# Modulation products of a hybrid decoder step: two segments with 512 moving columns, head chunks as split fp32r products

## Chip, cores and metric

One core of one Trainium2 chip runs the whole step. The metric is the device time in microseconds (us) of one execution; a kernel's figure is the median of its runs.

## What is computed

One decoder layer over 1024 prompt rows and 8 x 8 sample rows, model width 1024. Only the first part matters here: `mod` holds six segments of 1024 values for each of nine conditioning vectors (one prompt, eight samples), and each is used as a shift, scale or gate.

```
mod = jax.nn.silu(c) @ w_ada[l] + b_ada[l]
sh1, sc1, g1, sh2, sc2, g2 = jnp.split(mod, 6, axis=-1)
h = _rmsnorm(x, norm1_w[l]) * (1.0 + sc1[:, None]) + sh1[:, None]
mix, nc, ns = _mixer(h, conv_state[l], gla_state[l], w_in[l], ...)   # 4 gated-linear-attention heads
x = x + g1[:, None] * mix
h = _rmsnorm(x, norm2_w[l]) * (1.0 + sc2[:, None]) + sh2[:, None]
ffn = _moe(h, ...)                                                    # 64 experts
x = x + g2[:, None] * ffn
```

## The kernel before

The work is written by hand, engine by engine, with semaphores; nothing reorders it. Each engine runs its own list, so an instruction that waits holds back all that stands behind it on its engine. SP and POOL issue the transfers.

**Stage 1** (`stage1`) loads x, normalizes and transposes it into `hT`, computes the first two segments of `mod` (`SH1`, `SC1`), scales `hT` with them and splits it into a rounded fp32r part `h_hi` and the rest `h_lo` (ACT copies, DVE subtracts). The two segments are 16 pieces of 128 columns of `w_ada`. Each comes into one of four `slab` buffers and is the stationary operand; the moving operand is `cact`, silu(c) with nine columns (L306). An fp32 product is recorded as two weight loads and two matmuls, so the 16 x 8 products are 256 records. DVE adds the bias (L389); scaling, splitting and the small product `zT` follow.

**Stage 2** (`stage2`) is a loop over four heads. A head runs a gate product `wgk` (L628), then eleven products of 72 fp32r matmuls each (L611), numbered n, over a weight block that ACT has rounded (L731) and DVE has subtracted (L814), and a product for v (L647). Products 5 to 10 have the steps of the attention recurrence between them (`events`), handed between PE, DVE and ACT. The other four segments of `mod` are spread over the heads: eight chunks of 128 columns a head, 32 in all. PE computes a chunk in `claim(n)` just ahead of products n = 1, 2, 3, 4, 6, 7, 9 and 10, again as fp32 with nine moving columns (L621); SP loads the next chunk into the single buffer `wa` once the last one is used.

At the start of stage 2 POOL writes zeros and fill values to several DRAM buffers. The zeros come from a buffer `zero` that shares its place with `wa`, so SP waits for those writes (semaphore `blanks`) before its first load. That wait stands ahead of the load of `wgk` as well.

**Late stages** hold the output projections, the second norm, routing and the experts. The change doesn't touch them.

Of the kernel before, what the change touches and what calls it, by code (L numbers as in the profile page):

```python
# [23 lines left out]
ALU = mybir.AluOpType  # L24
# [7 lines left out]
P = 128  # L32
# [28 lines left out]
V_ADA, V_N1, V_N2, V_CONV, V_BGK, V_GNW, V_END = 0, 48, 56, 64, 88, 92, 94  # L61
SH1, SC1, G1, SH2, SC2, G2 = range(6)
# [86 lines left out]
def build(nc, a, o):  # L149
    ctx = ExitStack()  # L150
    with ctx:
        early = []

        def sem(name):
            early.append(nc.alloc_semaphore(name))
            return early[-1]

        def maker(stack):
            return lambda name, shape, dt=F32: stack.enter_context(nc.sbuf_tensor(name, shape, dt))

# [24 lines left out]
        g.h2_d, g.x1_d, g.tok_d, g.acc_d, g.mod_d = h2_d, x1_d, tok_d, acc_d, mod_d  # L185
        g.ident, g.ones, g.eps = ident, ones, eps
        g.lastT = sb("lastT", [P, KD, 18])
        modrw = sb("modrw", [P, KD * E])
        g.mod = modrw[:, 0:6 * KD * (NB + 1)].rearrange("p (j b) -> p j b", b=NB + 1)
        g.rw = modrw[:].rearrange("p (k e) -> p k e", k=KD)  # L190
        g.dense = Region(nc, ctx, "dense", 3 * KD * T)
        g.hT = g.dense.tile("hT", 0, [KD, T])
        g.hx = [g.dense.tile(f"h_{x}", (1 + i) * KD * T, [KD, T], F32R) for i, x in enumerate(("hi", "lo"))]

        with ExitStack() as front:
            sf = maker(front)
            g.stT = sf("stT", [P, KD, 16])
            g.vec = sf("vec", [P, V_END])
            g.amp = sf("amp", [P, KD, NB + 1])
            g.cact = sf("cact", [P, KD, NB + 1])  # L200
            g.wz = sf("wz", [P, KD, RANK])
            g.wz_s = [sf(f"wz_{x}", [P, KD, RANK], F32R) for x in ("hi", "lo")]
# [12 lines left out]
def stage1(g):  # L215
# [4 lines left out]
    NTT, NADA, R = NT + 1, 2 * KD, 4  # L220
    with ExitStack() as st:
# [6 lines left out]
        slab = [sb(f"slab{i}", [P, KD, P]) for i in range(R)]  # L228
# [10 lines left out]
        ada_in = [sem(f"f_adain{i}") for i in range(R)]  # L239
# [18 lines left out]
        def _(sp):  # L258
# [15 lines left out]
            for j in range(NADA):  # L274
                if j >= R:
                    sp.wait_ge(ada_mm, j - R + 1)
                sp.dma_start(slab[j % R][:], w_ada[:, :, j * P:(j + 1) * P]).then_inc(ada_in[j % R], 16)
                if j == NADA // 2:
                    sp.dma_start(g.wz[:], w_in[:, :, C_Z:C_Z + RANK]).then_inc(wz_in, 16)
                    for i, c in enumerate((C_Q, C_K)):  # L280
                        sp.dma_start(g.wr[i][:], w_in[:, :, c:c + P]).then_inc(q_in[i], 16)

        @blk.tensor
        def _(pe):
# [17 lines left out]
            pe.wait_ge(cact_ready, 1)  # L302
            for j in range(NADA):
                pe.wait_ge(ada_in[j % R], 16 * (j // R + 1))
# [3 lines left out]
                mm.then_inc(ada_mm, 1)  # L308
            pe.wait_ge(x_copied, NTT)
# [13 lines left out]
        def _(act):  # L323
# [3 lines left out]
            for t in range(NTT):  # L327
# [28 lines left out]
        def _(dve):  # L356
# [27 lines left out]
            for i in range(2):  # L384
                dve.wait_ge(w_hi, i + 2)
                V.tensor_tensor(g.ws[i][1][:], g.wr[i][:], g.ws[i][0][:].bitcast(F32), ALU.subtract).then_inc(w_lo, 1)
            dve.wait_ge(vec_ready, 2)
            dve.wait_ge(ada_mm, NADA)
            V.tensor_tensor(g.mod[:, 0:NADA, :], g.side[1][:, 0:NADA * (NB + 1)].rearrange("p (j b) -> p j b", b=NB + 1),  # L389
                            g.vec[:, V_ADA:V_ADA + NADA].unsqueeze(2).to_broadcast([P, NADA, NB + 1]), ALU.add).then_inc(mod_ready, 1)  # L390
# [46 lines left out]
def stage2(g):  # L437
# [8 lines left out]
    with ExitStack() as st:  # L446
# [11 lines left out]
        km = sb("km", [TS, NB, DK])  # L458
# [8 lines left out]
        once = Region(nc, st, "once", D)  # L467
        zero = once.tile("zero", 0, [D // 2])
        fill = once.tile("fill", D // 2, [B_, 2])
        wa = once.tile("wa", 0, [KD, P])  # L470
        w_ada = a["w_ada"][0].rearrange("(k p) f -> p k f", p=P)
        ada_in, ada_mm, mod2 = sem("wa_in"), sem("wa_mm"), sem("mod2")
        ADA = {1: 0, 2: 1, 3: 2, 4: 3, 6: 4, 7: 5, 9: 6, 10: 7}
        NADA = len(ADA)
# [95 lines left out]
        def _(sp):  # L570
# [31 lines left out]
        def _(pe):  # L602
# [119 lines left out]
        def _(act):  # L722
# [10 lines left out]
            with act.Fori(0, HEADS) as h:  # L733
# [33 lines left out]
                for e, (slot, t) in enumerate(((1, t1), (0, t2))):  # L767
                    product(3 + e)
# [5 lines left out]
                for kind, x, y in events:  # L774
                    if kind == "block" and x % 3 == 0:
# [25 lines left out]
        def _(dve):  # L801
# [6 lines left out]
            with dve.Fori(0, HEADS) as h:  # L808
                ch.loop(h, 12)
# [15 lines left out]
                def modulation(n):  # L825
                    at = h * NADA + (2 * KD + ADA[n])
                    V.tensor_scalar(g.mod[:, bass.ds(at, 1), :].rearrange("p j b -> p (j b)"), g.acc[n % 2][:, 2, 320:320 + NB + 1],
                                    g.vec[:, bass.ds(at + V_ADA, 1)], None, ALU.add)

                dve.wait_ge(s_kept, h + 1)  # L830
# [11 lines left out]
                x.then_inc(d_ready, 1)  # L842
                product(1)
# [5 lines left out]
                block(2)  # L849
                product(2)  # L850
# [11 lines left out]
                for e, (slot, t) in enumerate(((1, t1), (0, t2))):  # L862
                    dve.wait_ge(sig_ready, h * 2 + e + 1)
# [25 lines left out]
                V.tensor_tensor(km[:], kendT[0:TS, NT:NT + 1, :].to_broadcast([TS, NB, DK]),  # L889
# [31 lines left out]
                for kind, x, y in events:  # L921
# [5 lines left out]
                    slot = n % 2  # L927
                    if x % 3 == 0:
# [1286 lines left out]
```

## Time and profile before

| | us |
|---|---|
| median of 3 runs (lowest, highest) | 2759.99 (2757.27, 2761.72) |
| the profiled execution: its own time, its span | 2756.39, 2754.8 |
| busy in the span: PE, weight loads, DVE, ACT, POOL | 2480.0, 2200.8, 1300.9, 978.7, 451.7 |
| mean granted clock of PE | 0.930 of 2.4 GHz |

PE is TensorE, DVE VectorE, ACT ScalarE, POOL GpSimd. A row of the timeline gives start, duration, engine, line, operation, operands, count, and in brackets how long the engine sat idle before it and what ended that (PEld is PE's weight loads, SPq SP's queue). The granted clock has two levels, 1.0 (2.4 GHz) and 0.5 (1.2 GHz); a mean between them says how much of the stretch stood at either.

### The profile page before, as it was taken

What the parts mean: (1) busy time and instruction counts of PE and PEld (TensorE: products, weight loads), DVE (VectorE), ACT (ScalarE), POOL (GpSimd) and SP (SyncE); (2) the same over time, 40 slices, a digit from 0 to 9 for tenths busy, and PEclk for the clock granted to TensorE, in tenths of its full rate; (3) what the DMA queues carried; (4) which work ended last, traced back from release to release, by engine and by line L of the source; (5) the groups of instructions that cost most, each with busy time, mean ns of one, the idle gap of its engine ahead of it and who ended that gap; (6) DMA issues with size and microseconds to landing.
All of it is one profiled execution on the core that took longest, in us unless ns stands there. A gap on an engine that the chain in (4) does not pass through costs nothing.

```text
span 2754.8 us, 40363 instructions
## 1 busy us (share of the span) xinstructions
PE 2480.0 (90%) x13490; PEld 2200.8 (80%) x13491; DVE 1300.9 (47%) x1711; ACT 978.7 (36%) x1125; POOL 451.7 (16%) x342
## 2 busy tenths in 40 slices
PE   7499979989989994999999988999989899999970
PEld 7399879879979994999999866788878777888860
DVE  3222242242333224112225775776677776756737
ACT  2130021021013002112114332766677675656632
POOL 0100000000000000000000254233333333323314
PEclk7589989989999997999999989999999999999995
DMA  7341244324125114324324452999899999997965
GB/s 190 127 93 24 47 94 64 46 89 85 34 78 105 23 35 139 48 62 102 52 46 165 149 192 76 308 314 294 269 330 332 343 344 309 301 267 218 331 184 203
DMA packets 230248, 448.53 MB, mean 163 GB/s; under 512 B 18300, under 2 KB 155789, under 8 KB 213440
## 3 DMA queue, kind: packets, MB, share of 16 engines
q1 hardware_dynamic: 193008, 334.28, 40.4%
q0 software_dynamic: 35904, 108.29, 15.4%
q10 hardware_dynamic: 1232, 4.46, 0.4%
q8 instruction: 79, 1.29, 0.2%
q14 instruction: 25, 0.20, 0.0%
HBM read 372.95 MB, written 90.29 MB: 168 GB/s over the span
## 4 chain that ended last, share of the span: by engine, by line
PE 39%; DVE 7%; DMA 7%; issue 5%; ACT 2%; POOL 0%; ACTq 0%; SPq 0%; DVEq 0%; POOLq 0%
PE acc L1401 13%; DMA raw<-we_up 5%; PE side L1510 5%; PE side L1512 5%; PE side L1511 5%; PE acc L1510 2%; PE acc L1512 2%; PE acc L1511 2%; PE acc L1505 2%; PE acc L1437 2%; DVE wgul L2082 1%; DMA xb<-og_d 1%; ACT wguh L1727 1%; PE acc L1534 1%; DVE ya L2188 1%
## 5 line engine op out<-in xcount | busy, mean ns | idle before, releaser
L2082 DVE TENSOR_TENSOR wgul<-raw,wguh 128x1536 fp32r<-128x1536 f32 (+1 forms) x192 | 295.7, 1577 | 44.7 <-ACT wguh L1727 40.9
L1727 ACT ACTIVATE wguh<-raw 128x1536 fp32r<-128x1536 f32 (+1 forms) x192 | 244.0, 1338 | 54.4 <-DMA raw<-we_up 50.9
L1342 POOL DMA_INDIRECT acc_d<-ys,idx x97 | 191.4, 1974 | 354.3 <-ACT ys L1764 341.4
L1510 PE MATMUL side<-wguh,xe1l 128*128 (+1 forms) x424 | 177.2, 418 | 12.4 <-issue 12.4
L1333 POOL DMA_INDIRECT xg<-h_d,idx x97 | 123.9, 1278 | 321.6 <-PE acc L1505 307.3
L611 PE MATMUL acc<-h_hi,wi0hi 128*128 128x384 f32 (+1 forms) x480 | 176.2, 367 | 0.0
L1510 PE MATMUL side<-wguh,xe0l 128*128 (+1 forms) x416 | 172.4, 415 | 0.7 <-DVE wgul L2082 0.7
L1512 PE MATMUL side<-wguh,xe1h 128*128 (+1 forms) x424 | 167.9, 396 | 0.0
L1511 PE MATMUL side<-wgul,xe1h 128*128 (+1 forms) x424 | 167.5, 395 | 0.0
L789 ACT ACTIVATE hT<-side 128x256 f32<-128x256 f32 (+1 forms) x36 | 13.4, 372 | 433.5 <-PE side L682 385.7
L611 PE MATMUL acc<-h_lo,wi0hi 128*128 128x384 f32 (+1 forms) x480 | 167.0, 348 | 0.0
L611 PE MATMUL acc<-h_hi,wi0lo 128*128 128x384 f32 (+1 forms) x480 | 166.8, 347 | 0.0
L611 PE MATMUL acc<-h_hi,wi1hi 128*128 128x384 f32 (+1 forms) x480 | 164.7, 343 | 0.0
L1512 PE MATMUL side<-wguh,xe0h 128*128 (+1 forms) x416 | 163.9, 394 | 0.0
L1511 PE MATMUL side<-wgul,xe0h 128*128 (+1 forms) x416 | 163.0, 392 | 0.0
L2087 DVE TENSOR_TENSOR wdl<-rawd,wdh 128x2048 fp32r<-128x2048 f32 x65 | 148.7, 2288 | 29.8 <-ACT wdh L1731 28.8
L611 PE MATMUL acc<-h_hi,wi1lo 128*128 128x384 f32 (+1 forms) x480 | 158.8, 331 | 0.0
L611 PE MATMUL acc<-h_lo,wi1hi 128*128 128x384 f32 (+1 forms) x480 | 158.6, 330 | 0.0
L1322 POOL DMA_INDIRECT tok_d<-pair,dest x72 | 78.0, 1083 | 414.6 <-DVE dest L2014 393.9
L1764 ACT ACTIVATE ys<-acc,wsl 128x1024 f32<-128x1024 f32 x97 | 108.0, 1114 | 104.0 <-PE acc L1512 103.9
L556 POOL DMA_DIRECT2D yc_d<-hT x4 | 2.9, 728 | 857.3 <-DVE hT L956 857.3
L1731 ACT ACTIVATE wdh<-rawd 128x2048 fp32r<-128x2048 f32 x65 | 124.4, 1913 | 0.9
(401 smaller groups left out, 5867.0 us busy)
## 6 DMA issues: line engine op xcount, KB each, us to landing
raw<-we_gate SPq DMA_DIRECT2D x64, 1024.0 KB, 9.5
raw<-we_up SPq DMA_DIRECT2D x64, 1024.0 KB, 12.9
rawd<-we_down SPq DMA_DIRECT2D x64, 1024.0 KB, 7.5
win<-w_in SPq DMA_DIRECT2D x50, 512.0 KB, 8.5
wa<-w_ada SPq DMA_DIRECT2D x32, 512.0 KB, 8.9
slab<-w_ada SPq DMA_DIRECT2D x16, 512.0 KB, 5.3
wr<-w_in SPq DMA_DIRECT2D x16, 512.0 KB, 7.2
ya<-acc_d SPq DMA_DIRECT2D x16, 512.0 KB, 9.5
```

The source lines that it names most:

```text
L611: mm = nc.tensor.matmul(g.acc[slot][:, i, 0:w], ws[1 - slot][wi][:, k, :], g.hx[xi][:, k, s:s + w], start=(k == 0 and n == 0), stop=(k == ...
L1333: pool.indirect_dma_start(out=xg[u], out_offset=None, in_=g.h2_d, in_offset=bass.IndirectOffsetOnAxis(ap=g.idx[:, b:b + 1], axis=0), bound ...
L1342: pool.indirect_dma_start(out=g.acc_d[u], out_offset=bass.IndirectOffsetOnAxis(ap=g.idx[:, b:b + 1], axis=0), in_=ys[u], in_offset=None, c ...
L1401: mm = M(g.acc[p][:, i, 0:w], ws[p][wi][:, k, :], x[xi][:, k, c:c + w], start=(k == 0 and n == 0), stop=(k == KD - 1 and n == 2))
L1510: M(out, x[1], w[0], start=first, stop=False)
L1511: M(out, x[0], w[1], start=False, stop=False)
L1512: return M(out, x[0], w[0], start=False, stop=last)
L1727: A(wgu[0][:, 1 - p, :, lo:hi, :], src[:, :, lo:hi, :], ACT.Copy).then_inc(gu_hi, 1)
L1731: A(wd[0][:, p], rawd[p], ACT.Copy).then_inc(d_hi, 1)
L1764: A(ys[u].rearrange("p (a c) -> p a c", a=2), yps, ACT.Identity, scale=at).then_inc(ys_ready[u], 1)
L2082: V.tensor_tensor(wgu[1][:, 1 - p, :, lo:hi, :], src[:, :, lo:hi, :], wgu[0][:, 1 - p, :, lo:hi, :].bitcast(F32), ALU.subtract).then_inc(g ...
L2087: V.tensor_tensor(wd[1][:, p], rawd[p], wd[0][:, p].bitcast(F32), ALU.subtract).then_inc(d_lo, 1)
```

## The change

Three things. First, in stage 1 the operands change places: `cact` (nine columns) is stationary and `w_ada` moves, 512 columns a matmul, in four slabs of 2 MB that lie where `h_hi` and `h_lo` will be written; there is no ring of buffers any more. The result has nine partitions, so ACT copies it to `modrow` and PE turns it back, four transposes a slab. Second, `km` and not `wa` shares the place of the zeros, so the wait for `blanks` goes from SP to DVE, ahead of `km`. Third, a head chunk becomes two fp32r products: ACT rounds `wa` into `wa_hi`, DVE subtracts in place into `wa_lo`, and PE multiplies `wa_hi` with the twenty columns of `c2` (the rounded and the remaining part of `cact`) and `wa_lo` with the first ten; DVE adds the two halves.

```diff
             for j in range(NADA):
-                if j >= R:
-                    sp.wait_ge(ada_mm, j - R + 1)
-                sp.dma_start(slab[j % R][:], w_ada[:, :, j * P:(j + 1) * P]).then_inc(ada_in[j % R], 16)
-                if j == NADA // 2:
+                sp.dma_start(slab[j], w_ada[:, :, j * W:(j + 1) * W]).then_inc(ada_in[j], 16)
+                if j == NADA - 2:
                     sp.dma_start(g.wz[:], w_in[:, :, C_Z:C_Z + RANK]).then_inc(wz_in, 16)
                     for i, c in enumerate((C_Q, C_K)):
                         sp.dma_start(g.wr[i][:], w_in[:, :, c:c + P]).then_inc(q_in[i], 16)
...
+            def columns(j):
+                pe.wait_ge(mod_rows, j + 1)
+                for i in range(W // P):
+                    at = j * (W // P) + i
+                    mm = nc.tensor.transpose(g.acc[1][:, 2, at * (NB + 1):(at + 1) * (NB + 1)], modrow[:, at * P:(at + 1) * P],
+                                             g.ident[0:NB + 1, 0:NB + 1])
...
                 for k in range(KD):
-                    mm = nc.tensor.matmul(g.side[1][:, j * (NB + 1):(j + 1) * (NB + 1)], slab[j % R][:, k, :], g.cact[:, k, :],
+                    mm = nc.tensor.matmul(g.side[j % 2][0:NB + 1, :], g.cact[:, k, 0:NB + 1], slab[j][:, k, :],
                                           start=(k == 0), stop=(k == KD - 1))
...
-            sp.wait_ge(blanks, 1)
             with sp.Fori(0, HEADS) as h:
-                modulation(h, 0)
                 if True:
                     sp.wait_ge(prod, h * NBL + (PROD0 - 4))
                     sp.dma_start(wgk[:], a["w_gk"][0][:, bass.ds(h * DK, DK)]).then_inc(wgk_in, 16)
+                modulation(h, 0)
...
                     if n in ADA:
-                        pe.wait_ge(ada_in, h * (16 * NADA) + 16 * (ADA[n] + 1))
+                        pe.wait_ge(ada_lo, h * NADA + (ADA[n] + 1))
                         for k in range(KD):
-                            mm = nc.tensor.matmul(g.acc[n % 2][:, 2, 320:320 + NB + 1], wa[:, k, :], g.cact[:, k, :],
-                                                  start=(k == 0), stop=(k == KD - 1))
+                            nc.tensor.matmul(g.acc[n % 2][:, 2, 320:320 + 2 * NC], wa_hi[:, k, :], g.c2[:, k, :],
+                                             start=(k == 0), stop=False, skip_group_check=True)
+                            mm = nc.tensor.matmul(g.acc[n % 2][:, 2, 320:320 + NC], wa_lo[:, k, :], g.c2[:, k, 0:NC],
+                                                  start=False, stop=(k == KD - 1), skip_group_check=True)
...
+                def modulation(n):
+                    act.wait_ge(ada_in, h * (16 * NADA) + 16 * (ADA[n] + 1))
+                    nc.scalar.activation(wa_hi[:], wa, ACT.Copy).then_inc(ada_hi, 1)
...
+                def chunk(n):
+                    dve.wait_ge(ada_hi, h * NADA + (ADA[n] + 1))
+                    V.tensor_tensor(wa_lo, wa, wa_hi[:].bitcast(F32), ALU.subtract).then_inc(ada_lo, 1)
...
                 dve.wait_ge(side_free, h * 8 + 9)
-                V.tensor_tensor(km[:], kendT[0:TS, NT:NT + 1, :].to_broadcast([TS, NB, DK]),
+                dve.wait_ge(blanks, 1)
+                V.tensor_tensor(km, kendT[0:TS, NT:NT + 1, :].to_broadcast([TS, NB, DK]),
```

How SP's list begins in stage 2, before (`wa_mm` counts chunks used, `prod` products, `w_lo2` split blocks):

```order
L581 UNCONDITIONAL_BRANCH [waits blanks]
L573 ISA [waits wa_mm]
L573 DMA wa<-w_ada 128x8x128
L584 ISA
L585 ISA [waits prod]
L585 DMA wgk<-w_gk 16x128
L578 ISA [waits w_lo2]
L578 DMA win<-w_in 128x8x128
```

And now:

```order
L617 ISA [waits prod]
L617 DMA wgk<-w_gk 16x128
L606 ISA
L607 ISA [waits wa_mm]
L607 DMA wa<-w_ada 128x8x128
L612 ISA [waits w_lo2]
L612 DMA win<-w_in 128x8x128
```

`wgk` is now first, and nothing on SP waits for POOL.

DVE at the top of a head's list, now; before, the list began with the row of L882 (there L831):

```order
L878 TENSOR_TENSOR wa_lo<-wa,wa_hi 128x1024 [waits wa_hi_ready]
L881 REGISTER_ALU
L882 MEMSET S 128x256 [waits s_kept]
L885 SCALAR_TENSOR_TENSOR t<-t 128x1088 [waits gate_lin]
```

The subtraction for the chunk of product 1 stands behind everything that DVE did for the head before, and PE's first chunk waits for it.

DVE where product 6 ends, now. The first row is the last recurrence step in that product, the second the subtraction of the chunk that PE wants next, ahead of product 7; before, the row of L827 (bias) stood in its place:

```order
L963 SCALAR_TENSOR_TENSOR S<-S,hT,side 128x256 [waits gla_v,gla_mm]
L878 TENSOR_TENSOR wa_lo<-wa,wa_hi 128x1024 [waits wa_hi_ready]
L867 REGISTER_ALU
L872 COPY mcol<-acc 128x9 [waits prod]
L104 REGISTER_ALU
L873 ISA [waits dch2]
L873 SCALAR_TENSOR_TENSOR modrw<-acc,vec,mcol 128x9
L995 TENSOR_TENSOR t<-acc,hT 128x768 [waits free1]
```

ACT at the same place: its copy out of the last recurrence step of product 6 (L833), then the rounding of the chunk for product 7 (L784), then the next weight block:

```order
L833 ACTIVATE hT<-side 128x2x128 [waits gla_mm]
L783 REGISTER_ALU
L784 ACTIVATE wa_hi<-wa 128x1024 [waits wa_in]
L765 REGISTER_ALU [waits wr_in1]
L766 ACTIVATE wi1hi<-win 128x1024 [waits prod]
```

So the split of that chunk stands between the last recurrence step of product 6 and PE's next instruction. At the end of product 7 the split of the chunk for product 9 stands in the same way between the last step and the read-out of product 7.

## Rows read from the trace of the kernel before

**Rows 1.** The page, part 1: busy time, share of the span, instructions.

```profile
PE 2480.0 (90%) x13490; PEld 2200.8 (80%) x13491; DVE 1300.9 (47%) x1711; ACT 978.7 (36%) x1125; POOL 451.7 (16%) x342
```

**Rows 2.** Busy times in three stretches, then clock, DMA share, GB/s.

```profile
30.00:57.41 27.41, 27.41 (x136) 27.32 (x135) 0.34 (x2) 0.31 (x1) 0.00 (x0) 0.53 0.72 139
96.04:105.16 9.12, 9.12 (x55) 5.07 (x53) 5.27 (x5) 3.54 (x4) 0.00 (x0) 0.99 0.00 0
388.55:390.25 1.70, 1.70 (x18) 1.70 (x17) 1.27 (x3) 1.06 (x1) 0.00 (x0) 1.00 0.00 0
```

**Rows 3.** DMA view of 0 to 100 us: rate in 40 slices.

```profile
GB/s 11 17 224 387 398 418 371 207 290 290 69 7 38 196 186 200 112 115 228 141 82 81 157 246 269 275 199 86 150 210 0 0 0 0 0 0 7 0 0 0
```

**Rows 4.** Timeline of stage 1.

```profile
28.86 28.55 PE L306 MATMUL side<-cact,slab 128*128 128x9 f32 x144
...
59.39 1.06 ACT L339 ACTIVATE wi1hi<-win 128x1024 fp32r<-128x1024 f32 x1 [0.54 <-DMA win<-w_in]
...
85.28 0.31 DVE L389 TENSOR_TENSOR modrw<-side,vec 128x144 f32<-128x144 f32 x1 [23.57 <-PE side L306]
```

**Rows 5.** Timeline, PE: fp32 products with 1088 moving columns, two of them.

```profile
354.25 3.92 PE L717 MATMUL acc<-t,ones 128*128 128x384 f32 x12 [3.02 <-ACT t L793]
```

**Rows 6.** Timeline of the start of stage 2.

```profile
110.85 0.93 POOL L544 DMA_DIRECT2D h_d<-zero  x1 [0.32 <-POOL zero L539]
...
132.54 0.34 SPq L585 DMA_DIRECT2D wgk<-w_gk  x1
...
135.98 3.99 PE L628 MATMUL acc<-zT,wgk 16*128 16x384 f32 x6 [30.82 <-DMA wgk<-w_gk]
```

**Rows 7.** Timeline, weight loads of two fp32r products in a row.

```profile
1476.59 0.19 PEld L1437 LDWEIGHTS acc<-b_hi,mt_hi 128*128 128x128 f32 x1 [0.56 <-issue]
...
1476.70 0.19 PEld L1437 LDWEIGHTS acc<-b_hi,mt_lo 128*128 128x128 f32 x1
```

**Rows 8.** Timelines where heads 1, 2 and 3 begin.

```profile
370.47 1.35 DVE L965 SCALAR_TENSOR_TENSOR ogT<-hT,vec,ogT 128x1088 f32<-128x1088 f32 x1
370.75 3.58 PE L621 MATMUL acc<-cact,wa 128*128 128x9 f32 x16
...
602.51 0.81 PE L621 MATMUL acc<-cact,wa 128*128 128x9 f32 x3
...
605.51 1.35 DVE L965 SCALAR_TENSOR_TENSOR ogT<-hT,vec,ogT 128x1088 f32<-128x1088 f32 x1
...
826.05 0.38 PE L621 MATMUL acc<-cact,wa 128*128 128x9 f32 x1
...
830.61 1.35 DVE L965 SCALAR_TENSOR_TENSOR ogT<-hT,vec,ogT 128x1088 f32<-128x1088 f32 x1
```

**Rows 9.** Products 3, 4 of head 2; a load of head 1; splits by line.

```profile
634.04 0.31 PE L621 MATMUL acc<-cact,wa 128*128 128x9 f32 x2
...
639.28 0.37 SPq L573 DMA_DIRECT2D wa<-w_ada  x1
...
648.88 0.28 PE L621 MATMUL acc<-cact,wa 128*128 128x9 f32 x1 [1.07 <-DMA wa<-w_ada]
...
wa<-w_ada SPq DMA_DIRECT2D x1, 512.0 KB, 13.3
...
L731 ACT ACTIVATE wi1hi<-win 128x1024 fp32r<-128x1024 f32 x7 | 7.4, 1059 | 39.9 <-PE acc L611 37.6 <-DMA win<-w_in 2.3
...
L814 DVE TENSOR_TENSOR wi0lo<-win,wi0hi 128x1024 fp32r<-128x1024 f32 x7 | 8.6, 1222 | 11.2 <-ACT wi0hi L731 11.2
```

**Rows 10.** Timelines where products 6 and 7 of head 0 end.

```profile
269.37 1.95 PE L621 MATMUL acc<-cact,wa 128*128 128x9 f32 x16
269.47 0.38 ACT L789 ACTIVATE hT<-side 128x256 f32<-128x256 f32 x1 [8.62 <-PE side L682]
...
294.26 0.28 DVE L900 TENSOR_TENSOR scm<-side,maskp 128x128 f32<-128x128 f32 x1
...
295.48 0.38 PE L673 MATMUL side<-scm,v 128*128 128x128 f32 x2
```

More of the change, by code:

```diff
@@ L61 @@
 V_ADA, V_N1, V_N2, V_CONV, V_BGK, V_GNW, V_END = 0, 48, 56, 64, 88, 92, 94
+NC = NB + 2
 SH1, SC1, G1, SH2, SC2, G2 = range(6)
@@ L196, in build @@
             sf = maker(front)
-            g.stT = sf("stT", [P, KD, 16])
+            g.stT = g.lastT[:, :, 2:18]
             g.vec = sf("vec", [P, V_END])
[L199 to L202, printed above, removed]
+            g.c2 = sf("c2", [P, KD, 2 * NC], F32R)
             g.zT = sf("zT", [RANK, T])
@@ L227, in stage1 @@
         hT = g.hT
-        slab = [sb(f"slab{i}", [P, KD, P]) for i in range(R)]
+        slab = [g.dense.tile(f"slab{j}", KD * (T + j * W), [KD, W]) for j in range(NADA)]
+        modrow = sb("modrow", [NB + 1, NADA * W])
+        g.amp = sb("amp", [P, KD, NB + 1])
+        g.cact = sb("cact", [P, KD, NC])
+        g.wz = sb("wz", [P, KD, RANK])
+        g.wz_s = [sb(f"wz_{x}", [P, KD, RANK], F32R) for x in ("hi", "lo")]
         csig = sb("csig", [P, (NB + 1) * KD])
@@ L238, in stage1 @@
         x_turned, x_copied = sem("f_x_turned"), sem("f_x_copied")
-        ada_in = [sem(f"f_adain{i}") for i in range(R)]
+        ada_in = [sem(f"f_adain{i}") for i in range(NADA)]
+        mod_rows, mod_cols, c_hi = sem("f_mod_rows"), sem("f_mod_cols"), sem("f_c_hi")
         ada_mm, mod_ready, amp_ready = sem("f_ada_mm"), sem("f_mod_ready"), sem("f_amp_ready")
@@ L302, in _ @@
             pe.wait_ge(cact_ready, 1)
+            pe.wait_ge(vec_ready, 2)
+            def columns(j):
[4 more added lines that the diff above has]
+                                             g.ident[0:NB + 1, 0:NB + 1])
+                mm.then_inc(mod_cols, 1)
             for j in range(NADA):
-                pe.wait_ge(ada_in[j % R], 16 * (j // R + 1))
+                pe.wait_ge(ada_in[j], 16)
+                if j >= 2:
+                    pe.wait_ge(mod_rows, j - 1)
                 for k in range(KD):
-                    mm = nc.tensor.matmul(g.side[1][:, j * (NB + 1):(j + 1) * (NB + 1)], slab[j % R][:, k, :], g.cact[:, k, :],
+                    mm = nc.tensor.matmul(g.side[j % 2][0:NB + 1, :], g.cact[:, k, 0:NB + 1], slab[j][:, k, :],
                                           start=(k == 0), stop=(k == KD - 1))
                 mm.then_inc(ada_mm, 1)
+                if j:
+                    columns(j - 1)
+            columns(NADA - 1)
             pe.wait_ge(x_copied, NTT)
@@ L334, in _, with rows @@
                 A(rt[0:n, t:t + 1], ss[0:n, t:t + 1], ACT.Sqrt, scale=1.0 / D, bias=g.eps[0:n]).then_inc(root, 1)
+            act.wait_ge(cact_ready, 1)
+            A(g.c2[:, :, 0:NC], g.cact[:], ACT.Copy).then_inc(c_hi, 1)
+            def rows(j):
+                act.wait_ge(ada_mm, j + 1)
+                A(modrow[:, j * W:(j + 1) * W], g.side[j % 2][0:NB + 1, :], ACT.Copy).then_inc(mod_rows, 1)
+            for j in range(NADA - 1):
+                rows(j)
             act.wait_ge(wz_in, 16)
@@ L339, in _ @@
                 A(g.ws[i][0][:], g.wr[i][:], ACT.Copy).then_inc(w_hi, 1)
+            rows(NADA - 1)
             act.wait_ge(x_copied, NTT)
@@ L386, in _ @@
                 V.tensor_tensor(g.ws[i][1][:], g.wr[i][:], g.ws[i][0][:].bitcast(F32), ALU.subtract).then_inc(w_lo, 1)
+            dve.wait_ge(c_hi, 1)
+            V.tensor_tensor(g.c2[:, :, NC:], g.cact[:], g.c2[:, :, 0:NC].bitcast(F32), ALU.subtract)
             dve.wait_ge(vec_ready, 2)
-            dve.wait_ge(ada_mm, NADA)
-            V.tensor_tensor(g.mod[:, 0:NADA, :], g.side[1][:, 0:NADA * (NB + 1)].rearrange("p (j b) -> p j b", b=NB + 1),
-                            g.vec[:, V_ADA:V_ADA + NADA].unsqueeze(2).to_broadcast([P, NADA, NB + 1]), ALU.add).then_inc(mod_ready, 1)
+            dve.wait_ge(mod_cols, NADA)
+            V.tensor_tensor(g.mod[:, 0:2 * KD, :], g.acc[1][:, 2, 0:2 * KD * (NB + 1)].rearrange("p (j b) -> p j b", b=NB + 1),
+                            g.vec[:, V_ADA:V_ADA + 2 * KD].unsqueeze(2).to_broadcast([P, 2 * KD, NB + 1]), ALU.add).then_inc(mod_ready, 1)
             dve.wait_ge(mod_ready, 1)
@@ L465, in stage2 @@
         seqm = sb("seqm", [TS, NB])
-        once = Region(nc, st, "once", D)
+        once = Region(nc, st, "once", NB * DK)
         zero = once.tile("zero", 0, [D // 2])
         fill = once.tile("fill", D // 2, [B_, 2])
-        wa = once.tile("wa", 0, [KD, P])
+        km = once.tile("km", 0, [NB, DK])[0:TS]
+        mcol = sb("mcol", [P, NB + 1])
+        wa_hi = sb("wa_hi", [P, KD, P], F32R)
+        chunk_ = Region(nc, st, "chunk", KD * P)
+        wa, wa_lo = chunk_.tile("wa", 0, [KD, P]), chunk_.tile("wa_lo", 0, [KD, P], F32R)
         w_ada = a["w_ada"][0].rearrange("(k p) f -> p k f", p=P)
-        ada_in, ada_mm, mod2 = sem("wa_in"), sem("wa_mm"), sem("mod2")
+        ada_in, ada_hi, ada_lo, ada_mm, mod2 = sem("wa_in"), sem("wa_hi_ready"), sem("wa_lo_ready"), sem("wa_mm"), sem("mod2")
         ADA = {1: 0, 2: 1, 3: 2, 4: 3, 6: 4, 7: 5, 9: 6, 10: 7}
+        AHEAD = {6: 7, 7: 9, 9: 10}
         NADA = len(ADA)
@@ L745, in product @@
                     act.wait_ge(prod, h * NBL + (PROD0 + n + 1))
+                def modulation(n):
+                    act.wait_ge(ada_in, h * (16 * NADA) + 16 * (ADA[n] + 1))
+                    nc.scalar.activation(wa_hi[:], wa, ACT.Copy).then_inc(ada_hi, 1)
+                modulation(1)
                 product(0)
@@ L761, in _ @@
                 nc.scalar.activation(oT[:, 0, :], oT[:, 0, :], ACT.Exp, scale=1.0 / 16).then_inc(exps, 1)
+                modulation(2)
                 block(1, 2)
+                modulation(3)
                 block(2, 3)
@@ L767, in _ @@
                 for e, (slot, t) in enumerate(((1, t1), (0, t2))):
+                    modulation((4, 6)[e])
                     product(3 + e)
@@ L774, in _ @@
                 for kind, x, y in events:
+                    if kind == "block" and 5 + x in AHEAD:
+                        modulation(AHEAD[5 + x])
                     if kind == "block" and x % 3 == 0:
@@ L826, in modulation @@
                     at = h * NADA + (2 * KD + ADA[n])
-                    V.tensor_scalar(g.mod[:, bass.ds(at, 1), :].rearrange("p j b -> p (j b)"), g.acc[n % 2][:, 2, 320:320 + NB + 1],
-                                    g.vec[:, bass.ds(at + V_ADA, 1)], None, ALU.add)
+                    src = g.acc[n % 2][:, 2, 320:320 + 2 * NC]
+                    ch.step(V.tensor_copy(mcol[:], src[:, NC:NC + NB + 1]))
+                    V.scalar_tensor_tensor(out=g.mod[:, bass.ds(at, 1), :].rearrange("p j b -> p (j b)"), in0=src[:, 0:NB + 1],
+                                           scalar=g.vec[:, bass.ds(at + V_ADA, 1)], in1=mcol[:], op0=ALU.add, op1=ALU.add)
+                def chunk(n):
+                    dve.wait_ge(ada_hi, h * NADA + (ADA[n] + 1))
+                    V.tensor_tensor(wa_lo, wa, wa_hi[:].bitcast(F32), ALU.subtract).then_inc(ada_lo, 1)
+                chunk(1)
                 dve.wait_ge(s_kept, h + 1)
@@ L842, in _ @@
                 x.then_inc(d_ready, 1)
+                chunk(2)
                 product(1)
@@ L849, in _ @@
                 block(2)
+                chunk(3)
                 product(2)
@@ L862, in _ @@
                 for e, (slot, t) in enumerate(((1, t1), (0, t2))):
+                    chunk((4, 6)[e])
                     dve.wait_ge(sig_ready, h * 2 + e + 1)
@@ L927, in _ @@
                     slot = n % 2
+                    if n in AHEAD:
+                        chunk(AHEAD[n])
                     if x % 3 == 0:
```

10 lines of the change are left out of this document (5 added, 5 removed).

## Prediction

> **What bounds the kernel now.** The page comes first: PE is busy for 90% of the span and no other engine for half of it [rows 1], so the time goes where PE works slowly or waits. I then took the table of stretches, the timelines and the DMA view, stage by stage, for the three places of the change.
>
> Stage 1. The modulation products run from 28.86 us until the bias at 85.28 [rows 4]: 256 records, PE busy all along, at a mean granted clock of 0.53 [rows 2]. PE is not starved there; it loads 128 weight columns for every nine that it moves. All of stage 1 behind it hangs on the bias.
>
> Start of stage 2. PE waits 30.8 us for `wgk`, whose load is issued at 132.54, after POOL's writes of zeros that began at 110.85 [rows 6].
>
> The heads. PE is the bound, and a chunk is a small piece: 1.70 us at full clock [rows 2], 3.58 at half [rows 8]. What reaches PE late in a head adds to the time.
>
> The sum is made against the profiled execution's own 2756.4 us, 3.6 below the median of the runs shown; about 0.2% (5.5 us) is what a measurement here can tell from no change.
>
> **Stage 1, operands changed over.** New PE work: 32 products with 512 moving columns. The nearest fp32 row moves 2 x 1088 columns in 3.92 us at full clock, 1.80 ns a column [rows 5]; at half clock 1088 columns take 3.99 us, 3.67 ns [rows 6]. So 29.5 us at full clock and 60 at half, against 56.3 now. Which clock? The small product behind, with 16 stationary columns and long moving rows, stands at 0.99 [rows 2]; its shape is nearest to nine stationary columns and 512 moving ones, and I take full clock. PE then has the first three slabs done at 28.9 + 22.1 + 1 for transposes = 52 us.
>
> The loads: the rate view sums to 5.1 MB at 20 us, and x with the small inputs is 4.6 MB, so the slabs start near 18.5 us [rows 3]. A slab is 2.1 MB in pieces of 2 KB. The old slabs, in pieces of 512 B, came at 290 GB/s, x in pieces of 4 KB at about 400 [rows 3]: 7.2 or 5.2 us a slab; I take 6, between them. Ahead of the last slab stand `wz` and two blocks of `w_in`, for which the rate fell to some 80 to 160 GB/s from 47.5 us on; the second block was in at 59.4 [rows 3, 4], 12 us for 1.1 MB. The last slab is there at 18.5 + 18 + 12 + 6 = 54.5 (51.4 to 59.4), a little after PE wants it. Then eight products, 7.4; ACT's copy, four transposes and the bias, 1.6; a slow start after the wait, about 1: the bias ends at 64.5 against 85.6. **Gain 21 us**, between 14 (slow loads, a slow start) and 24. The copies of the earlier slabs and the splitting of `c2` fall into the time in which ACT and DVE have nothing else (0.3 us busy of 27 [rows 2]); without that cover they would cost about 3 us.
>
> **The wait for the zeros.** SP is free at the barrier, near 107 us. `wgk` took 3.4 us from issue to PE's start [rows 6]; the gate product then runs 4.0 us at half clock, until about 114.5, and the split of chunk 0, queued right behind `wgk`, is ready at about the same time. The first product of the head can start at 118.4 in place of 143.5: 25 us. But the zeros now share the DMA engines with two weight blocks and chunks 0 and 1 for 20 us and more. Chunk 1 is wanted some 14 us after chunk 0 is used, while that goes on; I take off 5 (0 to 8). **Gain 20 us** (17 to 25). The wait on DVE ahead of `km` comes some 70 us after the fill has ended; if it did bind, DVE's recurrence steps and PE behind them would stand.
>
> **A head chunk as two fp32r products.** Eight fp32 products were recorded as 16 pairs of load and matmul; the new form has 16 pairs too, each with 128 weight columns. Two fp32r loads in a row start 0.11 us apart [rows 7]; the old chunk takes 1.70 us for 16, 0.106 each [rows 2]. The load sets the pace in both, so PE's price stays 1.7 us. The lower bound would be half, if the matmul of twenty columns set it: that is a rival below. The upper bound is the old price, since nothing in the rows is slower per load. Expected: **0**.
>
> The Trainium skill (TensorE: Matmul & The Clock Gate, Weight-path perf modes) says that a fast weight load is on for 128 columns of a dtype other than FP32, and that 32-bit weights win nothing by it. By the first half of the sentence an fp32r chunk would cost half or less, by the second nothing would change; the 0.11 us agrees with the second.
>
> **The splits that it needs.** A copy on ACT takes 1.06 us, a subtraction on DVE 1.22 [rows 9], about 2.4 with the handing over, 32 times. ACT and DVE have the room; what counts is where PE stands waiting for the result.
>
> Where heads 1, 2 and 3 begin, DVE subtracts only after its last work for the head before, which ended 371.8, 606.9 and 832.0; the chunk had started at 370.75, 602.51 and 826.05 [rows 8]. With 1.3 for the subtraction it starts 2.4, 5.7 and 7.2 later: **loss 15**. DVE alone sets it, whatever ended PE's own wait before.
>
> Chunks of products 3 and 4. In head 2 the load for product 3 had landed when PE got there, at 634.04, and the one for product 4 came 1.07 us late [rows 9]. The first now comes 2.4 later. DVE subtracts it before it reads product 2 and frees the next weight block, behind whose load SP's next chunk load stands: that one was issued 5.2 us after 634.04 and took 9.6. So 5.2 + 9.6 + 2.4 = 17.2 from one chunk to the next, against 14.8: another 2.4. To the 4.8 I add 1.9 for one chunk a head that falls to the half-clock price (3.58 against 1.70). Head 1's load took 13.3 us, which makes it worse; heads 0 and 3 have some slack. 6.5 a head: **loss 26** (18 to 34).
>
> At the end of product 6 PE went into the chunk at once, at 269.37 [rows 10]. Now ACT first copies out the recurrence step (0.38), then rounds; DVE then subtracts: 2.8 us before PE may go on, and about 0.4 for the clock: **loss 13** over four heads. At the end of product 7 DVE waits the same 2.9 before its read-out; its score mask was ready at 294.54 and wanted at 295.48 [rows 10], so 1.9 a head shows: **loss 7.5**. At the end of product 9 the rounding is long done and a part of the subtraction shows, 0.3 a head: **loss 1**. DVE's extra bias operation hides in all of them.
>
> Sum: 15 + 26 + 13 + 7.5 + 1 = 62.5 lost, 41 gained: 21.5 slower, 2778 by the profile's own time. Against the median of the runs I give 2779.
>
> **The rivals.** *Offset.* Both gains at their upper ends (24 and 25) and the loads of chunks 3 and 4 quick enough (18): 54.5 lost, 49 gained, about 2762; with a little less lost, no change. For it speaks that load times range from 9.6 to 13.3 us; against it, that the losses of the head turns and of products 6 and 7 depend on no load.
>
> *Faster: the chunk products are cheap.* If an fp32r weight load for a short matmul took half of the 0.107, a chunk would take 0.85 us, 32 x 0.85 = 27 us less, and some 3 more where the clock is half: 2748. It decides from a chunk of about 1.0 us on (21.5 / 32 less than 1.7). Against it stands the 0.11 between loads [rows 7]. Or the turns and the splits hide better than I read them: also 2740 to 2754.
>
> *Stage 1 stays at half clock.* Then the 60 us of products end after 90 us, the bias at about 91, 6 later than now; the change doesn't do there what it says. 27 worse than my sum: 2805. The old products with nine moving columns, at 0.53 while PE counts as busy throughout [rows 2], speak for it: busy is not enough. Long moving rows at 0.99 speak against it.
>
> **How the numbers follow.** My sum 0.58 (its own range 2765 to 2796, from the bounds of the terms), offset 0.14, faster 0.18 (cheap products 0.11, better hiding 0.07), half clock 0.10. The range goes from 2747, where the cheap products would end, to 2803, just short of the half-clock case; it leaves about 2 in 10 outside. Slower by over 0.2%: 0.58 + 0.10 = 0.68; within: 0.14; faster: 0.18.
>
> **What the profile after would show.** The products of stage 1 at a clock near 1.0 with a wait for the last slab, and the bias near 64; `wgk` within 5 us of the barrier; the chunk records still 0.107 us apart; PE waiting on DVE's subtraction at every head's start, ahead of products 3 and 4 and of product 7, 2 to 7 us each; on products 8 a wait for the score mask. I am wrong if the chunk takes about 0.9 us, if PE finds the split chunk ready at those places, or if the clock in stage 1 stays at 0.5.

## Result and the profile after

The changed kernel takes 2802.45 us (median of 4 runs, 2791.51 to 2803.96), the kernel before 2758.63 beside it: a ratio of 1.0149 (95% interval 1.0121 to 1.0178), which is 43.8 us slower by the medians and 33 to 49 by the interval. The forecast was slower by 21.5, at 2779 within 2747 to 2803: the direction is right, the size half of what came. Of the experiments below, one run of the split alone (2983.14 us at a granted clock of 0.80) and one of unsplit chunks (3547.0 at 0.64) are left out of every median and ratio.

The page's first part answers to [rows 1] (busy time, share of the span, instructions):

```profile
PE 2495.2 (89%) x13314; PEld 2186.4 (78%) x13315; DVE 1342.8 (48%) x1777; ACT 1012.2 (36%) x1162; POOL 456.1 (16%) x342
```

Stretches of the changed kernel, columns as in [rows 2] (stretch, length, then busy times of PE, PEld, DVE, ACT and POOL, then clock, DMA share, GB/s): three slabs of stage 1, the last slab, one chunk at full and one at half clock, and all heads from the first product to the last.

```profile
28.91:50.05 21.14, 21.14 (x54) 4.52 (x52) 1.04 (x2) 1.17 (x2) 0.00 (x0) 1.00 0.96 239
54.20:62.93 8.73, 8.73 (x17) 1.64 (x18) 0.24 (x2) 0.00 (x0) 0.00 (x0) 0.80 0.00 0
368.07:369.77 1.70, 1.70 (x18) 1.70 (x17) 1.30 (x4) 1.06 (x1) 0.00 (x0) 1.00 0.00 0
350.37:353.80 3.43, 3.43 (x16) 3.43 (x17) 0.22 (x1) 3.37 (x4) 0.18 (x1) 0.50 0.80 321
...
96.80:1072.80 976.00, 885.57 (x5123) 823.35 (x5123) 314.66 (x484) 169.96 (x206) 8.70 (x12) 0.89 0.34 63
```

The same stretch of all heads in the kernel before, which was not shown above:

```profile
143.30:1034.20 890.90, 846.54 (x5123) 788.57 (x5123) 273.66 (x421) 140.34 (x175) 8.70 (x12) 0.93 0.32 62
```

Two things are to be read here. The heads grew by 85.1 us with the same 5123 matmuls. And only 46.0 of that is PE without work (44.4 to 90.4, length less busy time); the other 39.0 is the same work done more slowly, at a mean clock of 0.89 in place of 0.93.

Stage 1, for [rows 4] (timeline):

```profile
28.91 13.90 PE L320 MATMUL side<-slab,cact 128*9 128x512 f32 x32
...
54.20 8.73 PE L320 MATMUL side<-slab,cact 128*9 128x512 f32 x16 [3.73 <-DMA slab<-w_ada]
...
64.13 0.31 DVE L419 TENSOR_TENSOR modrw<-acc,vec 128x144 f32<-128x144 f32 x1 [9.69 <-PE acc L311]
```

Full clock for three slabs, a wait for the last (0.80 behind it), and the bias at 64.13: this is the forecast nearly to the microsecond (54.5 for the slab, 64.5 for the end of the bias).

Start of stage 2, for [rows 6], with the loads of the first two chunks and ACT's roundings of them:

```profile
86.11 0.36 SPq L617 DMA_DIRECT2D wgk<-w_gk  x1
86.75 0.37 SPq L607 DMA_DIRECT2D wa<-w_ada  x1
...
88.84 3.86 PE L663 MATMUL acc<-zT,wgk 16*128 16x384 f32 x6 [4.72 <-DMA wgk<-w_gk]
...
90.98 1.06 ACT L784 ACTIVATE wa_hi<-wa 128x1024 fp32r<-128x1024 f32 x1 [12.55 <-DMA wa<-w_ada]
...
93.35 0.38 PE L654 MATMUL acc<-c,wa_hi 128*128 128x20 f32 x1 [0.65 <-DVE wa_lo L878]
...
97.10 0.37 SPq L607 DMA_DIRECT2D wa<-w_ada  x1
...
113.92 1.06 ACT L784 ACTIVATE wa_hi<-wa 128x1024 fp32r<-128x1024 f32 x1 [6.75 <-DMA wa<-w_ada]
```

Of the wait of 30.8 us, 4.7 are left. The second chunk's load, issued at 97.10, lands 16.8 us later, beside POOL's writes.

The turn to head 1, for [rows 8], and the end of product 6 of head 0, for [rows 10], with the read of the score mask in product 8:

```profile
347.83 1.35 DVE L1022 SCALAR_TENSOR_TENSOR ogT<-hT,vec,ogT 128x1088 f32<-128x1088 f32 x1
349.10 1.22 DVE L878 TENSOR_TENSOR wa_lo<-wa,wa_hi 128x1024 fp32r<-128x1024 f32 x1
...
350.37 0.39 PE L654 MATMUL acc<-c,wa_hi 128*128 128x20 f32 x1 [5.29 <-DVE wa_lo L878]
...
237.79 0.38 ACT L833 ACTIVATE hT<-side 128x256 f32<-128x256 f32 x1 [8.68 <-PE side L717]
...
238.07 1.05 ACT L784 ACTIVATE wa_hi<-wa 128x1024 fp32r<-128x1024 f32 x1
...
239.15 1.22 DVE L878 TENSOR_TENSOR wa_lo<-wa,wa_hi 128x1024 fp32r<-128x1024 f32 x1 [0.88 <-ACT wa_hi L784]
...
240.43 0.38 PE L654 MATMUL acc<-c,wa_hi 128*128 128x20 f32 x1 [2.68 <-DVE wa_lo L878]
...
270.46 0.48 PE L708 MATMUL side<-scm,v 128*128 128x128 f32 x2 [1.45 <-DVE scm L955]
```

These are the waits that the prediction described: DVE behind the output gate, the split behind the last recurrence step, the late score mask. Behind product 4 of head 1 stands one that it did not describe:

```profile
418.82 0.37 SPq L607 DMA_DIRECT2D wa<-w_ada  x1
...
435.67 1.06 ACT L784 ACTIVATE wa_hi<-wa 128x1024 fp32r<-128x1024 f32 x1 [18.97 <-DMA wa<-w_ada]
436.63 1.12 ACT L813 ACTIVATE t<-acc 128x768 f32<-128x768 f32 x2
...
440.79 1.28 DVE L929 COPY v<-side 128x512 f32<-128x512 f32 x2
...
441.52 0.58 PE L682 MATMUL side<-wvhi,h_hi 128*128 128x256 f32 x1 [7.45 <-DVE v L929]
```

The chunk is that of product 6, which PE wants 40 us later. ACT stood 18.97 us waiting for its load, and the sigmoid of product 4, DVE's gate, DVE's copies of v and PE's product for v stood behind it. The load took 16.8 us from its issue. In the kernel before, the load in the same place, issued at 433.69, was hardly quicker (its size, then us to landing), but there ACT did not wait for it:

```profile
wa<-w_ada SPq DMA_DIRECT2D x1, 512.0 KB, 15.6
```

From the start of each product in the timelines, summed over the heads (after less before, us), with the forecast beside it. "Split alone" is the run of that name below. (A head has ten products of 72 matmuls, numbered 1 to 10, and not eleven.)

| stretch | forecast | after | split alone |
|---|---|---|---|
| up to the first product of head 0 | -46 | -46.5 | +1.3 |
| product 1 to 2 | +5 | +6.1 | -2.3 |
| 2 to 4 | +26 | +17.8 | +12.2 |
| 4 to 5 (the product for v is in it) | 0 | +14.7 | +11.3 |
| 6 to 7 | +13 | +16.2 | +17.0 |
| 7 to 9 | +7.5 | +9.7 | +10.7 |
| 5 to 6 and 9 to 10 | +1 | +1.6 | -2.9 |
| 10 to 1, three turns of a head | +15 | +18.7 | +17.3 |
| last product to the end | 0 | +6.2 | +4.8 |
| sum | 21.5 | 44.5 | 69.5 |

(The forecast's first rows are its gains of 21 and 25, and the 5 that it took off for the loads beside the writes. Each row is rounded by itself.)

### The profile page after: what moved, and what is told of

Same layout as the page of the kernel before. It is cut to its first block, busy times and chain, and to the rows that moved or that the text cites. A ratio compares the mean times of both kernels' runs of the same rounds, so it can differ in the third digit from the quotient of the medians.

```text
span 2799.3 us, 40188 instructions
## 1 busy us (share of the span) xinstructions
PE 2495.2 (89%) x13314; PEld 2186.4 (78%) x13315; DVE 1342.8 (48%) x1777; ACT 1012.2 (36%) x1162; POOL 456.1 (16%) x342
## 4 chain that ended last, share of the span: by engine, by line
PE 39%; DVE 7%; DMA 6%; issue 5%; ACT 2%; POOL 0%; SPq 0%; ACTq 0%; DVEq 0%; POOLq 0%
PE acc L1458 12%; PE side L1567 5%; PE side L1569 5%; PE side L1568 5%; DMA raw<-we_up 4%; PE acc L1567 3%; PE acc L1569 3%; PE acc L1568 2%; PE acc L1562 2%; PE acc L1494 2%; DVE wgul L2139 1%; DMA wr<-w_in 1%; DMA xb<-og_d 1%; ACT wguh L1784 1%; DVE ya L2245 1%
## 5 line engine op out<-in xcount | busy, mean ns | idle before, releaser
L2139 DVE TENSOR_TENSOR wgul<-raw,wguh 128x1536 fp32r<-128x1536 f32 (+1 forms) x192 | 295.6, 1577 | 44.5 <-ACT wguh L1784 40.9
L644 PE MATMUL acc<-h_hi,wi0hi 128*128 128x384 f32 (+1 forms) x480 | 182.1, 379 | 0.0
L833 ACT ACTIVATE hT<-side 128x256 f32<-128x256 f32 (+1 forms) x36 | 13.4, 373 | 446.0 <-PE side L717 399.2
```

What stands on the lines that cost most here:

```text
L644: mm = nc.tensor.matmul(g.acc[slot][:, i, 0:w], ws[1 - slot][wi][:, k, :], g.hx[xi][:, k, s:s + w], start=(k == 0 and n == 0), stop=(k == ...
L2139: V.tensor_tensor(wgu[1][:, 1 - p, :, lo:hi, :], src[:, :, lo:hi, :], wgu[0][:, 1 - p, :, lo:hi, :].bitcast(F32), ALU.subtract).then_inc(g ...
```

## Experiments

**Each part alone.** Three theories were to be told apart. The split costs where it stands in the queues (A); the shifted loads collide with the writes of zeros (B); and, from the rivals, the chunk products changed their price. The last falls by the rows above: 1.70 us at full and 3.43 at half clock for the fp32r form, 1.70 at full clock for the old one [rows 2].

Unsplit chunks in the changed kernel:

```diff
-                        pe.wait_ge(ada_lo, h * NADA + (ADA[n] + 1))
+                        pe.wait_ge(ada_in, h * (16 * NADA) + 16 * (ADA[n] + 1))
                         for k in range(KD):
-                            nc.tensor.matmul(g.acc[n % 2][:, 2, 320:320 + 2 * NC], wa_hi[:, k, :], g.c2[:, k, :],
...
+                            mm = nc.tensor.matmul(g.acc[n % 2][:, 2, 320:320 + NB + 1], wa[:, k, :], g.cact[:, k, :],
...
-                modulation(1)
...
-                chunk(1)
```

> The changed kernel with the head chunks as they were before (fp32, nine moving columns, no split); stage 1 and the new home of the zeros stay. Theory A (the loss is the split: PE waits for ACT's rounding and DVE's subtraction where they stand, and the single buffer is held longer, so loads come later): the 85 us that the heads lost in the changed kernel's trace go, the two gains at the front (46 us to the first product) stay: 2708 to 2722 us. Theory B (a good part of the loss comes from the front: loads of head 0 and 1 shifted against the writes of zeros and fill, so that chunks are late whatever their form): 15 to 30 of the 85 stay, 2725 to 2745 us.

Measured 2724.7 us, ratio 0.9874 (0.9853 to 0.9896), beside 2760.56. The heads, from the first product to the last:

```profile
93.20:986.70 893.50, 850.84 (x5123) 793.46 (x5122) 273.02 (x421) 140.36 (x176) 9.98 (x15) 0.94 0.37 70
```

They take 893.5 us, 42.7 of it without work (before: 890.9 and 44.4): 82.5 of the 85.1 us are gone, and the first product starts 50.2 earlier. The median lies 3 above A's range and at the lower edge of B's. In the profiled execution the heads leave B nothing, but it took 2711.72 us, 13 less than the other three, and no profile shows where those 13 lie. So the profile speaks for A, the median alone leaves B's lower edge open, and the next run decides.

The split alone (stage 1 and SP's wait as before; `km` stays at the zeros' place). Of its edit only the part on SP is shown:

```diff
+            sp.wait_ge(blanks, 1)
             with sp.Fori(0, HEADS) as h:
+                modulation(h, 0)
                 if True:
...
-                modulation(h, 0)
```

> The kernel before with the split head chunks alone: stage 1 as before, SP still waits for the zeros. Theory A: the loss of the heads without that of head 0 during the fill (about 11 us of the 85): 2759 + 74, 2825 to 2845 us. Theory B: the loss is smaller, 2785 to 2815 us, since the loads are not shifted.

Measured 2826.62, ratio 1.0267 (1.0228 to 1.0306): 66 us by the medians, 74 by the ratio, as A said. Its heads:

```profile
144.70:1099.10 954.40, 875.28 (x5123) 814.80 (x5123) 314.80 (x484) 170.61 (x207) 8.71 (x12) 0.91 0.30 58
```

That is 954.4 us with PE busy for 875.3: 34.7 more without work than before, and 28.7 of slower work. No load is shifted against the writes here, so the loss is the split's. The table shows the same places as in the changed kernel, apart from product 1 to 2: nothing is lost there as long as SP waits for the writes, and 5.0 us are with the zeros' new home alone.

Stage 1 alone, and the zeros' new home alone; their edits are the first and the second part of the change's diff:

> The kernel before with stage 1's operands changed over and nothing else. Theory A: the bias 21 us earlier and all of it kept to the end: 2735 to 2741 us. Theory B: what is won at the front is given back in part, because POOL's writes start 21 us earlier as well and nothing else overlaps them: no reason for it here, so the same; a rest of 5 us or more lost would speak against both.

> The kernel before with km in place of the chunk buffer at the zeros' place, so that SP no longer waits for POOL; nothing else. Theory A: 25 us won at the first product of head 0, of which the loads beside the fill take back 3 to 8: 2738 to 2744 us. Theory B: the collision of the fill with the loads takes back 10 or more: 2745 to 2755 us.

Stage 1 alone: 2744.93, ratio 0.9947 (0.9931 to 0.9963), 15 us; its first product starts 24.2 earlier and its heads are 2.6 longer, but the part behind the heads is 6.2 longer than in the profile of before. So its gain is 4 us short of A's range, and by the mark set ahead (5 us or more lost of the 21) it speaks against both theories; in the profiles most of what is missing lies behind the heads. The zeros alone: 2738.87, ratio 0.9926 (0.9905 to 0.9946), 20 us, inside A: the first product starts 25.8 earlier, 5.0 come back between products 1 and 2.

**The split for product 6, put behind DVE's copies of v** (in ACT's list it now stands behind the sigmoid of product 4):

```diff
-                    modulation((4, 6)[e])
+                    if e == 0:
+                        modulation(4)
                     product(3 + e)
...
+                modulation(6)
                 for kind, x, y in events:
...
+                chunk(6)
                 dve.wait_ge(side_free, h * 8 + 9)
```

> The changed kernel with the split of the chunk for product 6 (on ACT and on DVE) put behind the gate of product 4 and DVE's copies of v, nothing else moved (DVE waits once more between its two bias operations of product 3). Theory A (in-order queue: nobody needs that split yet, but ACT waits for its load ahead of the sigmoid of product 4, and DVE's copies of v and PE's product for v wait behind): the stretch from product 4 to product 5, which lost 14.7 us over the heads, comes back to within 3 us of before, 2785 to 2792 us. Theory B (the loads are late there whatever stands behind them, PE waits for the weights of v): no change, 2799 to 2806 us.

Measured 2785.96, ratio 1.0097 (1.0080 to 1.0114). The stretch from product 4 to 5 loses 2.7 us in place of 14.7. ACT's list in head 1:

```profile
418.09 1.14 ACT L814 ACTIVATE t<-acc 128x768 f32<-128x768 f32 x2 [5.89 <-PE acc L644]
...
432.58 1.06 ACT L784 ACTIVATE wa_hi<-wa 128x1024 fp32r<-128x1024 f32 x1 [11.79 <-DMA wa<-w_ada]
```

The load is still late, at 432.6, and nobody minds: the sigmoid came 14 us before it. This is theory A.

**The splits for products 7, 9 and 10 inside the recurrence ahead:**

```diff
-        AHEAD = {6: 7, 7: 9, 9: 10}
+        EARLY = {9: 7, 21: 9, 27: 10}
...
+                        if x in EARLY:
+                            chunk(EARLY[x])
```

> The changed kernel with the splits for products 7, 9 and 10 put into the recurrence steps ahead (inside products 6, 8 and 9, some 7 us before their ends). Theory A (the place of the split in the queues): the 16.2 us at the end of product 6 and the 9.7 of products 7 and 8 go, 2773 to 2782 us. Theory B (the loads land too late for it, so that the split then blocks the recurrence steps): less than 10 us won or a loss, 2792 to 2815 us.

Measured 2772.37, ratio 1.0054 (1.0034 to 1.0075): theory A, 0.6 us below its range. Products 6 to 7 lose 0.5 in place of 16.2, 7 to 9 1.6 in place of 9.7. In head 0 DVE now subtracts during product 6 and PE goes straight on:

```profile
231.79 1.23 DVE L878 TENSOR_TENSOR wa_lo<-wa,wa_hi 128x1024 fp32r<-128x1024 f32 x1
...
237.91 0.28 PE L654 MATMUL acc<-c,wa_hi 128*128 128x20 f32 x1
```

**The first chunk of a head unsplit, and then all three edits:**

```diff
-                chunk(1)
...
+                        if n == 1:
+                            pe.wait_ge(ada_in, h * (16 * NADA) + 16)
+                        else:
+                            pe.wait_ge(ada_lo, h * (NADA - 1) + ADA[n])
```

> The changed kernel with the first chunk of each head as before (fp32, nine columns, no split), the other seven split. Theory A (at a head's turn PE waits for DVE's subtraction behind the output gate): the 18.7 us of the three turns go, 2780 to 2787 us. Theory B (PE would wait there for the load or fall to half clock anyway): less than 6 us won, 2796 to 2805 us.

> The three edits together: split for product 6 behind the copies of v, splits for products 7, 9 and 10 inside the products ahead, first chunk unsplit. Theory A (each loss stands in its own place): 14 + 24 + 18 = 56 us won, 2740 to 2752 us; what stays against unsplit chunks is the 24 us of products 2 to 4. Theory B (they cover one another: PE waits for the next late thing): 20 to 40 us won, 2762 to 2782 us.

The first chunk unsplit: 2790.92, ratio 1.0114 (1.0095 to 1.0133), between the two theories. The turns lose 2.1 us in place of 18.7, as A said, but product 1 to 2 now loses 17.2 in place of 6.1. Head 2 shows why:

```profile
598.23 3.58 PE L658 MATMUL acc<-cact,wa 128*128 128x9 f32 x16
...
616.16 1.09 ACT L806 ACTIVATE hT<-hT 128x1088 f32<-128x1088 f32 x1
617.16 1.04 ACT L791 ACTIVATE wa_hi<-wa 128x1024 fp32r<-128x1024 f32 x1
...
619.51 0.28 PE L661 MATMUL acc<-c,wa_hi 128*128 128x20 f32 x1 [2.98 <-DVE wa_lo L888]
```

PE comes earlier to the second chunk, whose rounding stands behind the exponentials of the gate on ACT. All three edits: 2762.46, ratio 1.0013 (0.9997 to 1.0028), 40 us won where A's simple addition wanted 56: at the edge of B. The losses do cover one another, and what comes next is again a split in a queue.

**The second rounding ahead of those exponentials:**

```diff
+                modulation(2)
                 act.wait_ge(scan_ready, h + 1)
...
-                modulation(2)
                 block(1, 2)
```

> The kernel with the three edits, and ACT's rounding of the second chunk put ahead of the last three exponentials of the gate, in the gap in which ACT waits for DVE's scan (DVE's subtraction stays behind the scan). In the trace with the three edits PE waits 2.3, 3.0 and 3.0 us for that chunk in heads 1 to 3, though its load had long landed. Theory A (the rounding stands behind the exponentials): these waits go, and the 10 us that the stretch from product 1 to 2 lost in heads 1 to 3 shrink to 3 or less; 6 to 9 us under the kernel with the three edits. Theory B (PE finds the next thing late, the chunk of product 3): 0 to 3 us under it.

Measured 2755.18, ratio 0.9968 (0.9949 to 0.9987), 7.3 us under the three edits by the medians, and the intervals do not overlap: A. ACT rounds at 596.62 in head 2, ahead of the gate's exponentials:

```profile
596.62 1.04 ACT L791 ACTIVATE wa_hi<-wa 128x1024 fp32r<-128x1024 f32 x1
...
602.56 1.09 ACT L807 ACTIVATE hT<-hT 128x1088 f32<-128x1088 f32 x1
```

The stretch from product 1 to 2 loses 1.6 us in heads 1 to 3 (10.1 with the three edits). Only this stretch can be read across the two profiles: the profiled execution here took 2762.23 us, 9.5 more than that of the three edits, and the heads show 10.7 us of slower work although PE waits 4.6 less.

**A version that beats both.** Unsplit chunks, the last slab ahead of `wz` and `w_in`, and then a second chunk buffer, so that each load is issued one chunk earlier:

```diff
-                if j == NADA - 2:
+                if j == NADA - 1:
...
-                sp.wait_ge(ada_mm, h * NADA + (i + 1))
-                sp.dma_start(wa, w_ada[:, :, bass.ds(h * D + (2 * D + i * P), P)]).then_inc(ada_in, 16)
+                sp.wait_ge(ada_mm, h * NADA + max(1, i))
+                sp.dma_start(wa[i % 2], w_ada[:, :, bass.ds(h * D + (2 * D + i * P), P)]).then_inc(ada_in[i % 2], 16)
...
                 modulation(h, 0)
+                modulation(h, 1)
```

> The kernel with unsplit head chunks, and in stage 1 the last slab loaded ahead of wz and the two blocks of w_in. The changed kernel's trace shows a wait of 3.7 us for that slab and its eight products at 8.7 us in place of 7.0. Theory A (the slab stands behind 1.1 MB of other loads, nothing else): the bias 5 to 6 us earlier, about 58.5 us, all of it kept: 5 us under the kernel with unsplit chunks. Theory B (the blocks of w_in then come late for ACT, which stands ahead of its copy of the last rows): 0 to 2 us won.

> The same with two buffers for the unsplit chunk, so that each load is issued one chunk earlier. Theory A (what PE still waits ahead of chunks, 8.8 us in the kernel with unsplit chunks, is the load that can start only when the chunk before is used): these waits and the half-clock stretches behind them go, 10 to 15 us under the kernel above. Theory B (the DMA engines are the limit there, the weight blocks then come later by as much): less than 4 us.

The slab first: 2717.73, ratio 0.9869 (0.9838 to 0.9899), against 0.9874 without it. The bias does come at 58.66 and the first product 4.6 earlier, as A said, but the intervals overlap: the time tells nothing. Two buffers: 2694.27, ratio 0.9750 (0.9718 to 0.9782), the fastest kernel here, and 23 us under the one above by the medians, more than A's 10 to 15. Who waited for the chunk's load with two buffers:

```profile
  PEld acc L644: 0.9, 1
```

and in the changed kernel for its split (time, times):

```profile
  PEld acc L654: 56.3, 19
  PE acc L654: 48.3, 15
```

The heads with one buffer, then with two:

```profile
88.50:986.80 898.30, 853.65 (x5123) 795.47 (x5123) 273.02 (x421) 140.52 (x175) 10.36 (x16) 0.94 0.37 69
91.50:966.10 874.60, 839.52 (x5124) 782.86 (x5123) 273.00 (x421) 140.37 (x175) 10.25 (x15) 0.95 0.37 71
```

The heads are 23.7 us shorter: 9.6 less without work, and 14.1 in which the same work went faster, at a mean clock of 0.95 in place of 0.94. That is more than A allowed for. The two profiled executions as a whole differ by 14.8 only, as the later one gives back 3.0 ahead of the heads and 5.9 behind them.

## Why the prediction was half right

That the range holds the 2802 is luck: its end of 2803 was set just short of the half-clock case, which did not come, and the sum's own range ended at 2796.

**Stage 1** (21 forecast): the bias came 21.2 earlier, through the steps as they were written: full clock, a slab at 54.2, a wait of 3.7. The half-clock rival is out. **The zeros** (25 less 5): the front gained 46.5 in all and product 1 to 2 gave 6.1 back; 40.4 net against 41.

**The chunk products** (0): 1.70 us before and after; the rival of cheap products is out. Of the two halves of the rule quoted ahead (the Trainium skill, TensorE: Matmul & The Clock Gate, Weight-path perf modes), the trace goes with the one that sees no gain for 32-bit weights.

**The turns** (15): 18.7, by the mechanism forecast. **Ends of products 6 to 9** (13, 7.5 and 1): 16.2, 9.7 and 1.6 for the last with product 5 to 6. The wait at product 6 was 2.68 us in each head, against 2.8 forecast; what it cost beyond its length was more than the 0.4 that I gave it. **Products 3 and 4** (26): 17.8, so this term was 8.2 too dear and hid, by luck, as much of what others had too cheap. No run takes these two chunks apart.

Two steps failed. The first makes 14.7 of the 23.0 us by which the profile exceeds the sum. It is the sentence "ACT and DVE have the room; what counts is where PE stands waiting for the result". It made me price the eight splits by who wants their result, and the split for product 6, wanted 40 us later, got no price at all. But its engine has to wait for the load, and all that stands behind it waits too: 14.7 us, 12.3 of them in head 1, shown by moving this one split (2.7 left). The Trainium skill (PSUM — Partial Sum Buffer, Engine vs sequencer instructions) calls the queues of ScalarE and VectorE strictly first in, first out; the 18.97 us of ACT agree.

The second is a size: the clock. The sum holds 1.9 us a head for products 3 and 4 and 0.4 for product 6, together 9 of 62.5. The heads show 46.0 us more without work, less than what I had summed as waits, and with them 39.0 of slower work. The split alone shows 34.7 and 28.7, the second buffer 9.6 and 14.1 the other way. This is no fixed price, though: with the splits for products 7, 9 and 10 early, 36.2 more without work than before come with 17.6 of slower work, and stage 1 alone goes the other way, 7.3 less without work and 9.9 of slower work:

```profile
119.10:1012.60 893.50, 856.39 (x5123) 798.57 (x5123) 273.14 (x421) 140.48 (x175) 8.70 (x12) 0.93 0.35 62
```

So some 10 us of slower work come and go from one profile to the next without a wait to explain them. The 39.0 stand clear of that; what one wait costs beyond its length is not shown.

**What stays open** is the 6.2 us behind the last product, where the change does nothing. All twelve other profiles were 2.5 to 9.2 us longer there than the one of before, the five without split chunks 2.5 to 8.4, the seven with them 4.8 to 9.2. So a part of it is not the split's; the profiled execution of before was itself 2.2 below its median. A second buffer for the split chunks was not tried.

## What to carry to other kernels

An instruction that nobody waits for yet still costs all that is queued behind it, if its own input is late: follow every added wait down its engine's list, not only to the one who wants the result. Price waits of TensorE not only with their length: here 46.0 us of them came with 39.0 of slower work, though not at a fixed rate. And before fp32 weights are split into fp32r halves for a product that only loads weights, look at how far apart the loads are: here they did not come closer, while a second buffer for the old form gave 1.2% (0.9750 against 0.9869).

## What was not expected of the hardware

A product with 20 and 10 moving columns in fp32r took to the hundredth of a microsecond what nine columns in fp32 took (1.70 us), at the same clock. And of two loads of the same form and size (512 KB), the one issued at 86.75, just ahead of POOL's writes, took 4.2 us, and the one issued at 97.10, beside them, 16.8. But the writes are not the only cause of such a time: the load at 418.82 took 16.8 us too, where POOL wrote nothing and the DMA engines moved 65 GB/s (405 to 440 us). Why it was slow was not tried.
